# A decoder layer on eight cores: FFN2 in tiles of four blocks, mixer in tiles of two, twenty mixer norms made in FFN1, and the fold of FFN2's down weights in memory of the DMA descriptor scratch

## Chip, cores and metric

One Trainium2 chip, all 8 cores. Each core works on half a sequence of 8192 tokens by itself; there is no communication. The metric is the device time of one execution in microseconds (us), on the slowest core.

## What is computed

```python
def reference(x, c, w_ada, ...):                      # x (4, 8192, 1024) float32
    mod = (silu(c) @ w_ada + b_ada).reshape(b, 9, 1024)   # shift, scale, gate for three sub-layers
    h = modulate(x, sh1, sc1)                         # LayerNorm without affine, times (1+scale), plus shift
    y = swiglu(h, ffn1_w_gate, ffn1_w_up, ffn1_w_down)    # hidden 2816
    x = layer_norm(ALPHA * x + 0.5 * g1 * y, ln1_g, ln1_b)
    h = modulate(x, sh2, sc2)
    y = token_mix(h, w_in, attn_sinks, pool_w_mix, pool_scale, w_out)
    x = layer_norm(ALPHA * x + g2 * y, ln2_g, ln2_b)
    h = modulate(x, sh3, sc3)
    y = swiglu(h, ffn2_w_gate, ffn2_w_up, ffn2_w_down)
    return layer_norm(ALPHA * x + 0.5 * g3 * y, ln3_g, ln3_b)
```

`token_mix` projects to 1280 columns (q of 8 heads of 64, k and v of 2 heads, 512 columns for pooling), attends in a window of 128 tokens with a sink logit per head, averages over the last 2, 4, 8 and 16 tokens in four groups, and projects back with `w_out`.

## The kernel before

A core has 33 blocks of 128 tokens: block 0 is the halo, blocks 1 to 32 its own. The work is written as strands (generators), and a planner, `Weave`, weaves them into five instruction streams before the program is built: at each step it takes the strand whose next instruction can start first by the planner's own times, ties by rank. The engines then run their streams strictly in this order. So a stream's order is fixed, and an instruction that waits holds all behind it on its engine.

**FFN1** (`gateup1`, `gate_and_up`, `p_gateup1`, L532; `p_down1`, L736) runs over 11 tiles of three blocks (384 tokens). All its weights stay in memory as bf16: `wgu` from G on (90112 bytes a partition), `wd1` from W on. A gate group and an up group of eight matmuls each fill a PSUM bank of the ring `FB` (four banks); ScalarE takes silu (L541), VectorE multiplies (`v_gated`, L550) into `aT`. Tiles 9 and 10 run together and share the weights. `p_down1` adds a block's two halves to x (`v_add`, L641), `tail1` makes the LayerNorm (`v_affine`: bn_stats L652, gamma pass L662, beta pass L668; GpSimd's power -0.5, `o_pow`, L339) and stores x1 to DRAM (`s_store`, L675).

**Mixer** (`mixer`, `pre_mix`, `p_proj`, `p_attend`): `pre_mix` fetches x1 again, makes the norm (`layer_stats`, L322; ScalarE `a_normal`, L347) and transposes it, on TensorE for the first tiles (`p_transpose`, L367; evacuated by `a_evac`, L389, and `v_evac`, L407), by DMA for the others (`by_dma`, `s_transpose`). `p_proj` makes q (L1392), k (L1403), v (L1416), `p_attend` the rest of a block (L1502 to L1565). Tiles of three blocks. The mixer's tiles are woven between the end of FFN1 and FFN2.

**FFN2** (`ffn2`; gate and up L1767, down L1802) runs over the same tiles of three blocks, 10 of them and one of two. Its weights don't fit, so `s_stream` fetches all of them again for every tile, in blocks of up to 1 MB, from bf16 copies in DRAM (`scr_gu`, `scr_d`) into the ring `WR` of six slots (`ring2`; one at G + 81920, four from W on, one at A1). The swish is a tanh on ScalarE (L1717) and two VectorE passes (`v_swish2`, L1724, and `v_gated2`, L1735); the second writes `aTs[0]` at A0. The slots `XH`, which hold x of blocks 30 and 31 at the end of FFN1, lie in this memory, so the first `v_gated2` waits until both blocks' x1 are stored.

**Background work in FFN1** (rank 3): the products of silu(c) with `w_ada` (`s_ada`, `v_ada`, L1062, 48 steps through two buffers), folding the gates into `w_out` (`s_wout`, L1119) and into FFN2's down weights (`s_down2`, `v_down2`, L1178, three lanes), and 16 casts of weights to bf16 by GpSimd's own DMA queue (`o_casts`, L1196).

## Time and profile before

| | |
|---|---|
| median of 3 runs | 2266.4 us (2265.08 to 2267.6) |
| span of the profiled execution (slowest core) | 2263.8 us; its own time isn't on the page, the median lies 2.6 us above the span |
| spans of the eight cores | 2255.4 to 2263.8 us |
| TensorE matmuls | 13200, busy 97% of the span |
| VectorE, ScalarE, GpSimd | busy 64%, 28%, 9% |
| read from and written to HBM | 385 and 56 MB |

"Busy" is time in which at least one of the engine's instructions ran; matmuls overlap, so the time of one is the distance between starts in a dense stretch, not the mean duration on the page. A row such as `L532 PE MATMUL ... x3840 | 630.7, 327 | 5.3 <-DVE` has the instructions of one line, their busy time, the mean of one in ns, and the idle time ahead of them with what ended it.

### The profile page before, as it was taken

To read this page: it belongs to the slowest core of one execution; us is meant where nothing else is said; L and a number is where in the kernel's file an instruction comes from. 1 tells how busy PE (TensorE), PEld (TensorE's weight loads), DVE (VectorE), ACT (ScalarE), POOL (GpSimd) and SP (SyncE) were. 2 spreads that over 40 slices of the span, in tenths; PEclk is the share of its full clock that TensorE was granted. 3 is DMA by queue.
4 is the path that set the end of the run, shared out by engine and by line. 5 is a ranking of instruction groups with operands and counts; after the bars stand their busy time and mean duration, and the time that the engine had idled before them with its cause. 6 is when DMAs were issued, how large, how long until landed. Compare 5 with 4: busy or idle time off the path is not lost.

```text
span 2263.8 us, 39440 instructions; the slowest of 8 cores (2255.4 to 2263.8 us)
## 1 busy us (share of the span) xinstructions
PE 2200.0 (97%) x13200; PEld 1230.6 (54%) x13200; DVE 1449.3 (64%) x2935; ACT 634.5 (28%) x1457; POOL 198.4 (9%) x217
## 2 busy tenths in 40 slices
PE   1999999999999999999999999999999999999998
PEld 1554555555555556645555555555555555555556
DVE  5565454654655652377858685868586858696754
ACT  2421212212112122323333323332333242423211
POOL 0001210110100010001001010101010100010100
PEclk9999999999999999999999999999999999999999
DMA  9975999887436532054778566756665666565667
GB/s 301 331 248 171 183 170 202 202 179 181 133 133 203 179 103 84 1 187 136 242 178 248 165 233 177 251 168 226 194 238 168 225 202 230 156 232 165 235 202 245
DMA packets 206533, 436.07 MB, mean 193 GB/s; under 512 B 110720, under 2 KB 132992, under 8 KB 184832
## 3 DMA queue, kind: packets, MB, share of 16 engines
q1 hardware_dynamic: 171344, 417.64, 58.5%
q0 software_dynamic: 33696, 14.62, 5.6%
q8 instruction: 111, 1.82, 0.3%
q10 hardware_dynamic: 1296, 1.29, 0.2%
q14 instruction: 86, 0.70, 0.1%
HBM read 385.33 MB, written 56.10 MB: 195 GB/s over the span
## 4 chain that ended last, share of the span: by engine, by line
PE 91%; DMA 6%; DVE 1%; SPq 1%; issue 1%; ACT 0%; DVEq 0%; POOL 0%; ACTq 0%; POOLq 0%
PE ps L1767 27%; PE ps L532 24%; PE ps L1802 13%; PE ps L736 11%; PE ps L1416 3%; PE ps L1392 2%; PE ps L1565 2%; PE ps L1562 2%; DMA t_arena<-ffn_w_gu 2%; DMA t_arena<-w_ada_t 1%; PE ps L711 1%; DMA scr_x<-t_arena 1%; DMA t_arena<-x_c 1%; PE ps L1530 1%; PE ps L1502 1%
## 5 line engine op out<-in xcount | busy, mean ns | idle before, releaser
L532 PE MATMUL ps<-t_arena 128*128 128x384 bf16 x3840 | 630.7, 327 | 5.3 <-DVE t_arena L550 4.0
L1767 PE MATMUL ps<-t_arena 128*128 128x384 bf16 (+1 forms) x3872 | 625.3, 322 | 0.0
L532 PEld LDWEIGHTS ps<-t_arena 128*128 128x128 bf16 x3840 | 375.2, 98 | 257.2 <-issue 10.9
L1767 PEld LDWEIGHTS ps<-t_arena 128*128 128x128 bf16 x3872 | 376.5, 98 | 232.0 <-issue 3.7
L339 POOL TENSOR_TENSOR t_stt<-t_stt,t_mhalf 128x1 f32<-128x1 f32 x193 | 177.9, 923 | 2009.4 <-DVE t_stt L328 1005.4
L550 DVE TENSOR_TENSOR t_arena<-ps,t_sg 128x384 bf16<-128x384 f32 x242 | 134.5, 557 | 293.1 <-PE ps L532 269.3
L1802 PE MATMUL ps<-t_arena 128*128 128x512 bf16 x1408 | 312.6, 379 | 0.0
L736 PE MATMUL ps<-t_arena 128*128 128x512 bf16 x1320 | 289.0, 379 | 0.9 <-DVE t_arena L641 0.9
L541 ACT ACTIVATE t_sg<-ps 128x384 bf16<-128x384 f32 x242 | 117.6, 489 | 522.7 <-PE ps L532 519.3
L1717 ACT ACTIVATE t_arena<-ps 128x384 f32<-128x384 f32 (+1 forms) x242 | 116.6, 482 | 454.9 <-PE ps L1767 453.5
L641 DVE TENSOR_TENSOR t_arena<-ps,t_arena 128x512 f32<-128x512 f32 x194 | 132.7, 688 | 169.9 <-PE ps L736 71.2
L1802 PEld LDWEIGHTS ps<-t_arena 128*128 128x128 bf16 x1408 | 135.2, 98 | 160.6 <-issue 4.6
L736 PEld LDWEIGHTS ps<-t_arena 128*128 128x128 bf16 x1320 | 128.3, 98 | 154.2 <-issue 2.5
L1724 DVE SCALAR_TENSOR_TENSOR t_arena<-t_arena,ps 128x384 bf16<-128x384 f32 (+1 forms) x242 | 130.3, 539 | 105.7 <-ACT t_arena L1717 102.9
L347 ACT ACTIVATE t_arena<-t_arena,t_stt 128x1024 bf16<-128x1024 f32 x98 | 120.8, 1238 | 145.5 <-DVE t_stt L331 142.1
L1735 DVE TENSOR_TENSOR t_arena<-ps,t_arena 128x384 bf16<-128x384 f32 (+1 forms) x242 | 131.0, 542 | 22.8 <-PE ps L1767 15.8
L322 DVE BATCH_NORM_STATS2 t_stt<-t_arena 128x6 f32<-128x512 f32 x196 | 129.1, 677 | 9.1 <-DMA t_arena<-x_c 9.1
L652 DVE BATCH_NORM_STATS2 t_stt<-t_arena 128x6 f32<-128x512 f32 x190 | 125.0, 681 | 5.1 <-DVE t_arena L641 3.6
L668 DVE SCALAR_TENSOR_TENSOR t_arena<-t_arena,t_stt 128x1024 f32<-128x1024 f32 x95 | 121.4, 1278 | 8.3 <-POOL t_stt L339 7.4
L662 DVE SCALAR_TENSOR_TENSOR t_arena<-t_arena,t_stt 128x1024 f32<-128x1024 f32 x95 | 121.2, 1276 | 0.0
L1686 ACT ACTIVATE t_arena<-ps,t_att_s 128x128 f32<-128x128 f32 x256 | 90.5, 366 | 94.8 <-DVE t_att_s L1630 92.1
L431 ACT ACTIVATE t_arena<-t_arena,t_msc 128x384 bf16<-128x384 bf16 (+1 forms) x108 | 66.4, 688 | 73.5 <-DMA t_arena<-t_arena 73.5
(100 smaller groups left out, 1412.1 us busy)
## 6 DMA issues: line engine op xcount, KB each, us to landing
...
```

Source lines behind the costliest of these rows:

```text
L322: dve.bn_stats(out=st.ap[:, h * 6:h * 6 + 6], in_=src[:, h * 512:(h + 1) * 512]).then_inc(v_ln.sem, v_ln.up((key, h), 0.69))
L339: pool.tensor_tensor(out=st[:, 14:15], in0=st[:, 14:15], in1=mhalf[:, 0:1], op=ALU.pow).then_inc(o_rstd.sem, o_rstd.up(key, 1.0))
L532: ins = pe.matmul(bk.f[:, 0:384], lhsT=w[:, kc, which, s2 * 128:(s2 + 1) * 128], rhs=hT.ap[:, kc, 0:384], start=(kc == 0), stop=(kc == 7))
L550: dve.tensor_tensor(out=aT[:, fc, 0:384], in0=bu.f[:, 0:384], in1=sg.ap[:, 0:384], op=ALU.mult).then_inc(v_act.sem, v_act.up(("a1", t, fc) ...
L641: dve.tensor_tensor(out=v, in0=bk.f[:], in1=v, op=ALU.add).then_inc(v_res.sem, v_res.up((key, h), 0.69))
L652: dve.bn_stats(out=st.ap[:, h * 6:h * 6 + 6], in_=x.ap[:, h * 512:(h + 1) * 512]).then_inc(v_ln.sem, v_ln.up((key, h), 0.69))
L668: dve.scalar_tensor_tensor(out=x.ap, in0=x.ap, scalar=st.ap[:, 14:15], in1=lnt[1].ap, op0=ALU.mult, op1=ALU.add).then_inc(v_beta.sem, v_be ...
L736: ins = pe.matmul(bk.f[:], lhsT=aT[:, fc, b * 128:(b + 1) * 128], rhs=wd1[fc][:, h * 512:(h + 1) * 512], start=(fc == 0), stop=(fc == NFC ...
L1724: dve.scalar_tensor_tensor(out=wt.ap[:, 0:T], in0=th.ap[:, 0:T], scalar=1.0, in1=bg.f[:, 0:T], op0=ALU.add, op1=ALU.mult).then_inc(v_swi.s ...
L1735: dve.tensor_tensor(out=aTs[0][:, fc, 0:T], in0=bu.f[:, 0:T], in1=wt.ap[:, 0:T], op=ALU.mult).then_inc(v_act.sem, v_act.up(("a2", t, fc), ...
L1767: ins = pe.matmul(bk.f[:, 0:T], lhsT=wv[:, kc, gu, s2 * 128:(s2 + 1) * 128], rhs=hTs[0].ap[:, kc, 0:T], start=(kc == 0), stop=(kc == 7))
L1802: ins = pe.matmul(bk.f[:], lhsT=aTs[0][:, fc, b * 128:(b + 1) * 128], rhs=wv[:, i, :], start=(fc == 0), stop=(fc == NFC - 1))
```

## The change

- FFN2 runs in 8 tiles of four blocks (512 tokens), the mixer in 16 tiles of two (256). `hTf` is FFN2's transposed input (H0, 8 x 512), `aTf` its hidden activations (from A0 on). The weight ring has five slots.
- Blocks 7 to 26: the mixer's norm is made right behind x1 in FFN1 (`next_norm`), stored as bf16 (`scr_n2`), and the mixer's transposing DMA reads it from DRAM (`turned`). The fetch of x1 for it goes.
- Transposing DMAs are issued block by block (`normal_in_place`), each as soon as its norm is there.
- x1 of blocks 28 to 32: ScalarE makes the norm and GpSimd the gamma and beta passes (`o_affine`), not VectorE.
- The descriptor scratch of GpSimd's DMAs shrinks from its default of 16384 bytes a partition to 4096. The freed memory (E0) holds the gate row and one lane of the down fold, later two more x slots and two more norm slots.
- Background: four buffers for the `w_ada` products, in the order 8, 5, 3, 4, 6, 7; down fold in two lanes, the first beside the products; `w_out` last.
- New homes: x of block 29 in `XE` (H0), of block 32 in `XG` (G + 81920), x1 of blocks 3 and 4 for the mixer in `XM` (one at G + 86016). The weight slot at G + 81920 opens only behind these (`open_first`).

```diff
-    nc = bass.Bass("TRN2", target_bir_lowering=False)
+    nc = bass.Bass("TRN2", target_bir_lowering=False, dynamic_dma_scratch_size=4096)
...
+        def normal_in_place(rank, tag, i, key, src, hT, gate=()):
+
+            n2 = yield from NR.take()
+            spawn(rank, a_normal(key, n2.ap, src, n2.freed))
+            yield from until((a_norm, key), *gate)
+            yield from s_transpose(tag, i, n2.ap, (a_norm, key), n2.land, hT)
+            NR.give(n2, (n2.land, (tag, i)))
...
+        def o_affine(key, x, lnt, i):
+            yield POOL, (a_norm, key), (lnt[0].land, ("ln", i))
+            POOL.wait_ge(lnt[0].land, ("ln", i))
+            POOL.wait_ge(a_norm, key)
+            pool.tensor_tensor(out=x.ap, in0=x.ap, in1=lnt[0].ap, op=ALU.mult).then_inc(o_aff.sem, o_aff.up((key, "gamma"), 2.6))
...
+        EARLY = range(7, 27)
+
+        def next_norm(gb, x, done):
+
+            key = ("n2", gb)
+            layer_stats(2, key, x.ap, done, LN_EPS)
+            n2 = yield from NR.take()
+            spawn(2, a_normal(key, n2.ap, x.ap, n2.freed))
+            yield SP, (a_norm, key)
+            SP.wait_ge(a_norm, key)
+            sp.dma_start(out=rows(scr_n2, gb), in_=n2.ap).then_inc(n2.land.sem, n2.land.up(("sn2", gb), SP, 262144))
...
+        FIRST_POOL = 28
...
-        ORDER = [5, 3, 4, 6, 7, 8]
+        ORDER = [8, 5, 3, 4, 6, 7]
...
-                [Slot(view(A1, [4096]), wlands[5])]
...
-        THR = Ring([Slot(view(A1 + 12288 + i * 1536, [384], F32)) for i in range(2)])
-        WTR = Ring([Slot(view(A1 + 15360 + i * 768, [384])) for i in range(2)])
-        m_tiles = [[3 * i + 1, 3 * i + 2, 3 * i + 3] for i in range(10)] + [[31, 32]]
-        NT2 = len(m_tiles)
+        aTf = view(A0, [NFC, 512])
+        THR = Ring([Slot(view(A0 + 22528 + i * 2048, [512], F32)) for i in range(2)])
+        WTR = Ring([Slot(view(A0 + 26624 + i * 1024, [512])) for i in range(2)])
+        m_tiles = [[2 * i + 1, 2 * i + 2] for i in range(16)]
+        f_tiles = [[4 * i + 1, 4 * i + 2, 4 * i + 3, 4 * i + 4] for i in range(8)]
+        NTM, NT2 = len(m_tiles), len(f_tiles)
...
         def open_memory():
             yield from until(s9(10))
-            ring2[0].freed = [s9(10)]
-            WR.give(ring2[0], s9(10))
+            NR.give(n2_more, s9(7))
             last = (p_ffn, ("d1", 32, 1, 1))
             yield from until(last)
+            spawn(2, open_first())
             for w in ring2[1:]:
                 WR.give(w, last)
...
+        def open_first():
+            while ("x1", 32) not in STORED:
+                yield None
+            yield from until((a_norm, ("n2", 3)), (a_norm, ("n2", 4)))
+            WR.give(ring2[0], (STORED["x1", 32], ("x1", 32)), (a_norm, ("n2", 3)), (a_norm, ("n2", 4)))
...
+            def turned(i, gb):
+                while ("n2", gb) not in STORED:
+                    yield None
+                yield from s_transpose(("t2", t), i, rows(scr_n2, gb), (STORED["n2", gb], ("sn2", gb)), m_lands[i], hT_of(t))
```

Three places of the new order follow. First TensorE, from the mixer's last block before FFN1's end into FFN2. Before (L736 is FFN1's down, L367 transposes, L1392, L1403 and L1416 q, k and v, L1767 FFN2's gate and up):

```order
L736 MATMUL ps<-t_arena 128x512 x77
L367 MATMUL ps<-t_ident_bf,t_arena 128x128 x24
L736 MATMUL ps<-t_arena 128x512 x22
L1392 MATMUL ps<-t_arena 128x384 x32
L1403 MATMUL ps<-t_arena 128x384 x8
L1416 MATMUL ps<-t_arena 128x320 x16
L736 MATMUL ps<-t_arena 128x512 x11
L1416 MATMUL ps<-t_arena 128x320 x16
L367 MATMUL ps<-t_ident_bf,t_arena 128x128 x6
...
L1767 MATMUL ps<-t_arena 128x384 x32
```

After the change (L811 is the down, L371 transposes, L1883 FFN2's gate and up, L1495 q):

```order
L1668 MATMUL ps<-t_arena 128x512 x4
L811 MATMUL ps<-t_arena 128x512 x55
L371 MATMUL ps<-t_ident_bf,t_arena 128x128 x32
L1883 MATMUL ps<-t_arena 128x512 x120
L371 MATMUL ps<-t_ident_bf,t_arena 128x128 x16
L1883 MATMUL ps<-t_arena 128x512 x16
L1495 MATMUL ps<-t_arena 128x256 x32
```

The projections that stood between the last down matmuls and FFN2 come some 15 groups later; only 32 transposes are left there.

Second SyncE's queue around the last down matmul (`p_ffn`). Before (L675 stores x1 of blocks 30, 31 and then 32; L1322 streams weights):

```order
L675 DMA scr_x<-t_arena 128x1024 [waits v_beta] x2
L1322 DMA t_arena<-scr_gu 128x4096 [waits p_ffn,d_cast6]
L1322 DMA t_arena<-scr_gu 128x4096 [waits d_cast7]
L1322 DMA t_arena<-scr_gu 128x4096 [waits d_cast8]
L1322 DMA t_arena<-scr_gu 128x4096 [waits d_cast9]
L1322 DMA t_arena<-scr_gu 128x4096 [waits d_cast10]
L473 DMA t_arena<-scr_x 128x1024 [waits a_norm]
L675 DMA scr_x<-t_arena 128x1024 [waits v_beta]
```

After (L714 stores x1: block 30 first, then 31 and 32 as x2; L1404 streams weights):

```order
L714 DMA scr_x<-t_arena 128x1024 [waits o_aff]
L1404 DMA t_arena<-scr_gu 128x4096 [waits p_ffn,d_cast5]
L1404 DMA t_arena<-scr_gu 128x4096 [waits d_cast6]
L1404 DMA t_arena<-scr_gu 128x4096 [waits d_cast7]
L1404 DMA t_arena<-scr_gu 128x4096 [waits d_cast8]
L492 DMA t_arena<-scr_x 128x1024
L492 DMA t_arena<-scr_x 128x1024 [waits d_xt0]
L714 DMA scr_x<-t_arena 128x1024 [waits o_aff] x2
```

The first weight block (`d_cast5`) now waits for the last down matmul, and block 31's store has moved behind four weight blocks and two fetches.

Third VectorE after the change, where FFN2's first gated product (L1849) stands (L670 adds the last down half; L326 and L335 are norm statistics and their last step; L411 evacuates transposes; L1838 is the swish pass; `d_xh0`, `d_xh1` are the stores of blocks 30 and 31):

```order
L670 TENSOR_TENSOR t_arena<-ps,t_arena 128x512 [waits p_ffn]
L335 TENSOR_SCALAR t_stt<-t_stt 128x1 [waits o_rstd]
L326 BN_STATS t_stt<-t_arena 128x6 [waits v_res,a_norm]
L326 BN_STATS t_stt<-t_arena 128x6
L335 TENSOR_SCALAR t_stt<-t_stt 128x1 [waits o_rstd]
...
L411 TENSOR_SCALAR t_arena<-ps,t_msc 128x512 [waits d_h0,v_dot,p_tr]
...
L1838 SCALAR_TENSOR_TENSOR t_arena<-t_arena,ps 128x512 [waits a_tanh] x2
L1849 TENSOR_TENSOR t_arena<-ps,t_arena 128x512 [waits d_xh0,d_xh1,p_ffn,v_swi]
```

Before, one swish pass stood ahead of the first product; now two do. The second L335 is that of block 4's norm, which FFN2's first tile needs: it stands behind the add of the last down half.

## Rows read from the trace of the kernel before

**Rows 1.** The page: busy time of the engines, share of the span, instructions.

```profile
PE 2200.0 (97%) x13200; PEld 1230.6 (54%) x13200; DVE 1449.3 (64%) x2935; ACT 634.5 (28%) x1457; POOL 198.4 (9%) x217
```

**Rows 2.** TensorE's waits in the whole span: us in total, times, longest.

```profile
PE ps L598 <- ACT t_arena L389: 27.1, 1, 27.1
...
PE ps L532 <- DVE t_arena L550: 4.0, 3, 2.2
```

**Rows 3.** Timeline of TensorE, the last tile of two blocks.

```profile
2198.84 38.65 PE L1767 MATMUL ps<-t_arena 128*128 128x256 bf16 x352
2237.32 19.16 PE L1802 MATMUL ps<-t_arena 128*128 128x512 bf16 x88
```

**Rows 4.** Busy time by window: PE, PEld, DVE, ACT, POOL; then PEclk, DMA share, GB/s.

```profile
1062.00:1066.00 4.00, 2.90 (x32) 1.94 (x30) 3.07 (x6) 1.67 (x3) 0.87 (x1) 1.00 0.98 332
1066.00:1070.00 4.00, 3.21 (x16) 1.52 (x15) 3.19 (x9) 0.06 (x1) 0.00 (x0) 0.66 1.03 293
350.00:400.00 50.00, 47.77 (x254) 25.17 (x252) 25.55 (x47) 10.04 (x17) 4.15 (x4) 0.97 1.02 214
1100.00:1400.00 300.00, 300.00 (x1829) 167.00 (x1828) 213.94 (x460) 101.85 (x249) 27.13 (x33) 1.00 0.66 201
```

**Rows 5.** VectorE's waits, 230 to 520 us.

```profile
DVE t_arena L1119 <- DMA t_arena<-w_out_l: 3.8, 1, 3.8
```

**Rows 6.** Timeline of TensorE at the change to FFN2: start, us, line, [idle before].

```profile
1024.21 16.78 PE L736 MATMUL ps<-t_arena 128*128 128x512 bf16 x77
1040.83 1.50 PE L367 MATMUL ps<-t_ident_bf,t_arena 128*128 128x128 bf16 x24
...
1057.96 2.34 PE L1416 MATMUL ps<-t_arena 128*128 128x320 bf16 x16
...
1060.98 2.33 PE L1416 MATMUL ps<-t_arena 128*128 128x320 bf16 x16 [0.34 <-ACT t_arena L1465]
...
1065.24 0.49 PE L367 MATMUL ps<-t_ident_bf,t_arena 128*128 128x128 bf16 x6 [0.76 <-DVE t_arena L407]
...
1066.86 0.39 PE L1502 MATMUL ps<-t_arena 64*128 64x256 bf16 x4 [0.79 <-DVE t_arena L407]
...
1090.20 1.46 PE L1767 MATMUL ps<-t_arena 128*128 128x384 bf16 x8
1091.50 1.03 PE L1562 MATMUL ps<-t_arena 128*128 128x512 bf16 x4
```

**Rows 7.** The page's groups: line, engine, operation, count, busy us, mean ns of one.

```profile
L641 DVE TENSOR_TENSOR t_arena<-ps,t_arena 128x512 f32<-128x512 f32 x194 | 132.7, 688 | 169.9 <-PE ps L736 71.2
...
L652 DVE BATCH_NORM_STATS2 t_stt<-t_arena 128x6 f32<-128x512 f32 x190 | 125.0, 681 | 5.1 <-DVE t_arena L641 3.6
...
L347 ACT ACTIVATE t_arena<-t_arena,t_stt 128x1024 bf16<-128x1024 f32 x98 | 120.8, 1238 | 145.5 <-DVE t_stt L331 142.1
```

**Rows 8.** Timeline of SyncE's queue behind the last down matmul.

```profile
1058.26 3.79 SPq L1322 DMA_DIRECT2D t_arena<-scr_gu  x5
1062.15 0.40 SPq L473 DMA_DIRECT2D t_arena<-scr_x  x1
1064.40 0.32 SPq L675 DMA_DIRECT2D scr_x<-t_arena  x1
```

**Rows 9.** The five weight blocks (L1322), then the store at 1064.40 (L675): issue to landing.

```profile
DMA to landing us min/median/max: 6.6/14.1/18.4
...
DMA to landing us min/median/max: 18.3/18.3/18.3
```

**Rows 10.** Timeline of ScalarE's evacuations (L389) of transposes, near 1041 us.

```profile
1041.42 2.36 ACT L389 ACTIVATE t_arena<-ps,t_msc 128x384 bf16<-128x384 bf16 x4 [2.64 <-PE ps L367]
```

**Rows 11.** Timeline of GpSimd's power operation (L339), around the change to FFN2.

```profile
1046.37 1.45 POOL L339 TENSOR_TENSOR t_stt<-t_stt,t_mhalf 128x1 f32<-128x1 f32 x1 [4.44 <-DVE t_stt L658]
1050.15 0.55 POOL L339 TENSOR_TENSOR t_stt<-t_stt,t_mhalf 128x1 f32<-128x1 f32 x1 [2.33 <-DVE t_stt L328]
```

**Rows 12.** The 16 casts (L1196): issue to landing.

```profile
DMA to landing us min/median/max: 17.0/28.4/36.1
```

More of the change, by code:

```diff
@@ L1069, in v_ada @@
                     spawn(3, p_gate_row(sec))
[L1070 to L1080 removed]
+                    if sec == 8:
+                        spawn(3, a_gate_row(8, gate3, 0.25 / ALPHA))
+                        for ln in range(2):
+                            spawn(3, s_down2(ln))
+                            spawn(3, v_down2(ln))
+                    else:
+                        spawn(3, a_gate_row(5, gate2, 1.0 / ALPHA, DOTS_OVER))
+            spawn(3, s_wout())
         WO = {}
@@ L1104, in v_wout @@
             for c in range(8):
[L1105 removed]
+                yield from until((fst.land, ("wo", c)), (a_fold, ("row", 5, 1)), *([(fout.land, ("wo", c - 1))] if c else [(p_fold, "wmix")]))
                 if c >= 4:
@@ L1197, in o_casts @@
                 t0 += nb / 90e3
-        n2_own = [Slot(view(A1 + i * 2048, [1024])) for i in range(3)]
         def ffn1():
@@ L1343, in hT_of, with s_pre2 @@
         def hT_of(t):
-            return hTm0 if t <= 0 else hTs[1]
-        def s_pre2(gb):
-            x = yield from XR.take()
+            return hTm0 if t <= 0 else hTm
+        def s_pre2(gb, ring):
+            x = yield from ring.take()
             yield from until((STORED["x1", gb], ("x1", gb)))
@@ L1350, in s_pre2 @@
             PRE["n2", gb] = x
+        m_lands = [land(f"turn{i}") for i in range(2)]
         def pre_mix(t, blocks, gate):
@@ L1707, in pre_ffn2 @@
                 spawn(1, one(i, gb))
+            if by_dma(("t3", t)):
+                yield from until((p_ffn, ("gu2", t - 1, NFC - 1, 1)))
+                modulated(("t3", t), len(blocks), hTf, 2)
+                return
+            yield from until(*[(v_beta, ("x2", gb)) for gb in blocks])
             n2s.extend((yield from take_n2(len(blocks))))
             yield from until(*[(a_norm, k) for k in keys])
-            transposes(1, ("t3", t), n2s, keys, hTs[0], 2, NR)
+            while ("x1", 29) not in STORED:
+                yield None
+            hTf.freed = [s9(10), (STORED["x1", 29], ("x1", 29)), (a_norm, ("n2", 3)), (a_norm, ("n2", 4))]
+            transposes(1, ("t3", t), n2s, keys, hTf, 2, NR)
         def a_tanh2(t, fc, T, bg, th):
@@ L1891, in mixer @@
             yield from p_proj(-1, [0], False)
-            for t in range(NT2):
+            for t in range(NTM):
                 if t == 0:
@@ L1910, in ln_rows3 @@
         def ln_rows3():
-            yield from until(*[(v_beta, ("x1", gb)) for gb in range(NB_ALL)])
-            yield from s_norm_rows(ln3, 2, *[(v_beta, ("x1", gb)) for gb in range(NB_ALL)])
+            used = [(v_beta, ("x1", FIRST_POOL - 1)), (o_aff, ("x1", NB_ALL - 1))]
+            yield from until(*used)
+            yield from s_norm_rows(ln3, 2, *used)
         spawn(0, v_init())
```

355 lines of the change are left out of this document (203 added, 152 removed).

## The prediction

> **What bounds the kernel now.** I read the shares of busy time first, then TensorE's waits, then its timeline where FFN1 gives way to FFN2, then SyncE's DMAs there. The reader is to see four things.
>
> TensorE is busy for 2200.0 of 2263.8 us [rows 1]. Some 45 us of the rest lie before its first dense stretch (27.1 of them in one wait [rows 2]), and neither is touched. After the last matmul come 7.3 us: the last 88 matmuls start at 2237.32 [rows 3] and take 19.2. Only about 11 us of waits are spread between. In the middle of FFN2 TensorE has no idle at all, 300.00 of 300.00 us, at full clock and with 0.66 of the DMA engines' time used [rows 4]. So less weight traffic there, or less VectorE work, buys nothing by itself; what counts is the number of matmuls and the few places where TensorE waits.
>
> Such places are two. In FFN1 three waits for VectorE's gated product make 4.0 us [rows 2]; 2.2 of them lie between 350 and 400 us, where the clock drops too (mean 0.97 over 50 us, so 1.7 us lost) [rows 4]. VectorE works in order, and stood 3.8 us behind a late block of w_out [rows 5] and then behind a late dot, while the gated product behind it held PSUM banks. At the change from FFN1 to FFN2 the last down matmul ends at 1057.96; I call this T0. Waits of 0.34 (twice), 0.76 and 0.79 follow, 2.2 us in all, and the clock is at its lower level for part of 1066 to 1070 (mean 0.66), which costs another 1.7 [rows 4, 6]. FFN2's first group has its weights in memory by then: the first block of the stream was fetched before T0. Lost there now: 3.9 us.
>
> **The sum, part by part.** *Matmuls.* 77 of 512 columns take 16.62 us, 215.8 ns each; 8 of 384 take 1.30, 162.5 ns [rows 6]; 352 of 256 take 38.48, 109.3 ns [rows 3]. Gate and up in FFN2 were 3520 x 162.5 ns + 352 x 109.3 ns = 610.5 us and become 2816 x 215.8 ns = 607.7: -2.8. Three sweeps of the weights fewer, at -0, because no TensorE wait in FFN2 ends on a weight. Mixer q and k were 400 at 162.5 ns and 40 at 109.3 ns, 69.4 us, and become 640 at 109.3 ns, 70.0: +0.6. FFN2's first tile needs 32 transposes of 128 x 128 on TensorE, not 24: 24 took 1.50 us [rows 6], so +0.4. Matmuls in all: -1.8.
>
> *Moved norms.* Twenty mixer norms (two bn_stats of 0.68 us each [rows 7], three small VectorE operations, one ScalarE pass of 1.24 us [rows 7], one 256 KB store, one transpose now read from DRAM) leave FFN2, where they cost no TensorE time, for FFN1, where VectorE is about half busy (25.55 of 50 us [rows 4]). Both ways 0, as long as that idle VectorE time covers them. If it fails, the gated products come late, and TensorE stops once its four banks of 1.3 us each are full.
>
> *Down fold and dots.* Same number, other order, other memory; w_out now comes after the casts. The stalls can go (2.2 and 1.7 for the clock, and some small ones), and the dots, four in flight instead of two beside a fold of w_down, can make another. Bounds -5 and +5; I take 0, since the DMA engines are full there, 1.02 [rows 4], and nothing leaves that stretch but w_out.
>
> *The change to FFN2* is the largest term. The new order has nothing between the last down matmul and FFN2's first tile but the 32 transposes; before, q, k and v of a mixer tile stood there. And all weight slots are now freed by the last down matmul or later, since the first slot's memory holds x. (a) Weights: issued 0.3 us after T0 [rows 8], the first of five blocks landed 6.6 us later [rows 9]: T0+6.9. (b) The norm of block 4: its last VectorE step stands, in order, behind the add that waits for T0 and two bn_stats: 0.69 + 1.36 + 0.2, so T0+2.3, ScalarE 1.24 [rows 7], T0+3.6. ScalarE's four evacuations took 2.36 us at 384 columns [rows 10], 3.1 at 512, which with 0.2 for block 4's first transposes makes T0+6.9 as well. So the first group, 8 x 215.8 ns = 1.73 us, ends at T0+8.7. (c) VectorE's first gated product waits for the store of x1 of blocks 30 and 31 out of the memory that it overwrites. Before, that store was queued ahead of the weights. Now block 31's stands behind four weight blocks and two fetches. What that costs a row shows: the store at 1064.40, behind five blocks and a fetch (6.3 MB), landed 18.3 us later, at T0+24.7 [rows 8, 9]. Ahead of block 31's are 5.2 MB, with itself 5.8: at the same rate T0+22.8, at the 332 GB/s of 1062 to 1066 us [rows 4], from T0+2.3 on, T0+19.7. The product takes some 0.6 more. With four banks, and two swish passes that run ahead of the product, TensorE can do six groups until then. They end at T0+17.4, or at T0+19.1 with the clock's drop of 1.7 us, which an idle of 5 us makes near certain where 2.2 us sufficed. The store comes later than either, so it sets the end: TensorE goes on at T0+20.3 to T0+23.4, with 1.9 us of transposes and 10.4 of groups done. Lost are 8.0 to 11.1 us, in the middle 9.6, against 3.9 now: **+5.7**, bounds +4.1 and +7.2.
>
> *x1 of blocks 28 to 32 on GpSimd.* No row has such a pass. The nearest is VectorE over 1024 columns in two bn_stats, 1.36 us [rows 7], as the lower bound; 4.5 us is the upper, where two passes a block still fit between blocks 9.5 us apart. Block 31's norm pass ends near T0+2.2, so its store can be issued at T0+5 to T0+11, while the weights ahead of it move until T0+18: 0. They also touch VectorE. The power operation on GpSimd takes 0.55 us beside bn_stats, and 1.45 when VectorE starts a pass with two operands in SBUF just before it [rows 11]: the two exclude each other for a pass.
>
> The Trainium skill, "SBUF — State Buffer", section "SBUF: two separate sides", states the rule: GpSimd and a VectorE instruction with two SBUF inputs take a shared port pair as an exclusive lock, for the whole instruction. The rows agree, and the rule speaks against this part, because now VectorE would be the one that waits; it makes a rival below. "GPSIMD Engine Reference", section 3.1, has 4497 ns for 2048 columns, by which I estimate 2.3 us for one pass, and the sum stays as it is.
>
> *Last tile.* Four blocks now, so four half-blocks of 4.75 us follow each other at the end while VectorE needs about 4.9 for each of two full tails. +0.5 (0 to 2).
>
> Sum: -1.8 + 5.7 + 0.5 = +4.4. The profiled execution's span would go from 2263.8 to 2268.2. The median of the runs shown, 2266.4, is 2.6 above that span, which I keep: 2270.8, given as **2271.0 us**.
>
> **Rivals.**
> *A, faster:* the store of block 31 slips in among the weights on the sixteen engines, not behind them, and costs nothing. Then the change to FFN2 loses 6.9 - 1.9 = 5.0 us of idle and 1.7 for the clock, +2.8. And FFN1's stalls go: -3.9 for the one above with its clock, and 2.4 of smaller ones. 2266.4 - 1.8 + 2.8 + 0.5 - 6.3 = 2261.6; 2259.4 if the clock holds and the end costs nothing. For it: w_out leaves the casts. Against: the 18.3 us row.
> *B, slower: ring of descriptors.* It has 4096 bytes a partition, a quarter. A cast lands 17.0 to 36.1 us after its issue [rows 12], the code issues one per 23 us, and at one place three now stand together. If the ring can't hold those in flight, GpSimd stands in its queue, with the powers behind it, then VectorE, then TensorE. Each time costs 36 - 23 - 5.2 (four banks) = 8 us; two make 2271 + 16 = 2287. Before nothing of the kind shows, but the ring was four times as long.
> *C, slower: the port.* Block 4's two affine passes on VectorE each wait for a GpSimd pass of 1.4 to 4.5 us. (b) has 1.2 to 4.3 us of slack until the store (T0+20.3 to 23.4 against T0+19.1), so two waits of 1.4 hardly count and two of 4.5 add 5 to 8: 2276 to 2279.
> *D: transposes from DRAM are slower* than those from SBUF. The mixer's plan leaves 9 us for them; at two more in ten tiles, 2291. That the change doesn't do what it says shows as this too: a queue that runs late brings the norms back no gain.
>
> **How the numbers follow.** No change, within what a measurement of this kernel can tell, is 2261.9 to 2270.9 us (0.2%). My forecast case, 2263 to 2277 (the bounds of the change to FFN2, of FFN1 and of the end), has 0.61; it straddles 2270.9. A 0.14, B 0.10, C 0.10, D 0.05. Faster: A's 0.14 and 0.01 of the forecast's edge, 0.15. Same: 0.33 of the forecast. Slower: its other 0.27, and B, C and D, 0.52. The range 2262 to 2282 leaves out half or more of A, and most of B and D, some 0.2.
>
> **What would show it.** In the new profile: TensorE idle of about 5 us before the first 512-column gate group, ended by the weights or the evacuation, then idle of 1 to 5 us some six groups later, ended by VectorE's gated product, which itself waits for the store; one or two drops of the clock there; 2816 matmuls near 216 ns; no idle in mid FFN2. Wrong if TensorE passes T0 without idle, if FFN1 has idle of over 10 us (B), if GpSimd's cast issues show gaps with powers behind them, or if idle stands ahead of mixer projections (D).

## The result, and the profile after

The changed kernel takes 2318.0 us (2312.2 to 2320.0) beside 2265.7 of the kernel before: ratio 1.0222, 95% interval 1.0205 to 1.0238. That is 2.2% slower, far above the 2271 forecast and outside its range. The profiled execution has a span of 2313.9 us, 50.1 more than before. One execution of four, 2704.9 us, had a whole die at a mean clock of 0.82 to 0.83; such executions count in the medians, not in the brackets and ratios, while falls of the clock on a single pair of cores, told of below, stay in.

First the page's busy times and TensorE's waits in the whole span (us in total, times, longest), which answer to [rows 1, 2]:

```profile
PE 2206.7 (95%) x12352; PEld 1149.5 (50%) x12352; DVE 1430.0 (62%) x2808; ACT 636.7 (28%) x1429; POOL 223.5 (10%) x227
...
PE ps L624 <- ACT t_arena L393: 26.6, 1, 26.6
PE ps L371 <- ACT t_arena L351: 22.5, 4, 15.4
PE ps L558 <- DVE t_arena L670: 15.7, 3, 11.9
PE ps L558 <- DVE t_arena L576: 14.2, 5, 9.7
PE ps L558 <- ACT t_sg L567: 9.1, 4, 7.9
PE ps L558 <- DVE t_arena L454: 3.9, 1, 3.9
PE ps L1883 <- DVE t_arena L1849: 3.8, 1, 3.8
```

TensorE is busy 6.7 us longer and idle 43.4 longer. Nearly all the idle is new in FFN1: its gate and up matmuls (L558, before L532) wait 42.9 us by these rows, where three waits made 4.0 [rows 2], and their 3840 matmuls are busy 636.6 us, not 630.7. Busy time by window (columns as in [rows 4]) shows it, and the clock:

```profile
250.00:300.00 50.00, 42.14 (x246) 24.45 (x245) 22.12 (x49) 12.04 (x20) 6.03 (x7) 0.90 0.80 161
300.00:350.00 50.00, 38.10 (x196) 18.75 (x195) 26.36 (x45) 5.06 (x9) 5.64 (x5) 0.90 0.87 176
...
1104.00:1108.00 4.00, 2.25 (x22) 2.28 (x23) 1.22 (x6) 2.69 (x3) 4.00 (x3) 0.50 0.84 309
1108.00:1112.00 4.00, 4.00 (x21) 2.05 (x19) 1.51 (x4) 2.88 (x4) 1.41 (x2) 0.64 1.05 379
...
1124.00:1128.00 4.00, 3.90 (x11) 1.46 (x12) 1.83 (x3) 0.60 (x1) 0.00 (x0) 0.57 0.98 324
```

What do they wait for? VectorE, and VectorE waits for GpSimd's powers. Its waits from 250 to 550 us:

```profile
DVE t_arena L697 <- POOL t_stt L343: 38.8, 5, 15.3
DVE t_stt L335 <- POOL t_stt L343: 22.6, 5, 10.5
```

Before, the first of these was 2.3 us from 230 to 600 us. GpSimd itself has nothing to compute. Its timeline holds casts (L1260) and, right behind, powers (L343):

```profile
389.17 1.09 POOL L1260 DMA_DIRECT2D scr_gu<-ffn_w_gu  x1 [10.81 <-issue]
390.28 0.56 POOL L343 TENSOR_TENSOR t_stt<-t_stt,t_mhalf 128x1 f32<-128x1 f32 x1
417.09 1.10 POOL L1260 DMA_DIRECT2D scr_gu<-ffn_w_gu  x1 [26.25 <-issue]
...
446.87 1.09 POOL L1260 DMA_DIRECT2D scr_gu<-ffn_w_gu  x1 [14.46 <-issue]
447.98 0.56 POOL L343 TENSOR_TENSOR t_stt<-t_stt,t_mhalf 128x1 f32<-128x1 f32 x1
```

Issue to landing of the casts of 389.17 and 417.09:

```profile
DMA to landing us min/median/max: 27.6/27.6/27.6
...
DMA to landing us min/median/max: 29.5/29.5/29.5
```

389.17 + 27.6 = 416.8, and the next cast is issued at 417.09; 417.09 + 29.5 = 446.6, and the next at 446.87. So it is for all 15 casts behind the first: each is issued 0.26 to 0.40 us after the one ahead has landed. "issue" in the brackets is GpSimd standing, 216.5 us over the 15. Before, no cast had such a wait and two or three were in flight. The effect, 0.7 and 3.5 us later, on VectorE and on TensorE:

```profile
448.72 1.28 DVE L697 SCALAR_TENSOR_TENSOR t_arena<-t_arena,t_stt 128x1024 f32<-128x1024 f32 x1 [11.07 <-POOL t_stt L343]
...
451.47 0.80 PE L558 MATMUL ps<-t_arena 128*128 128x384 bf16 x2 [9.72 <-DVE t_arena L576]
```

VectorE's beta pass stood 11.07 us behind a power that stood behind a cast; the gated product (L576) behind the beta pass held TensorE's banks. TensorE's wait names VectorE; the reason is two queues away.

The Trainium skill, "DMA: Bandwidth & Descriptors", section "SWDGE vs HWDGE vs iDMA", places the rings of these descriptors in a carve-out of SBUF and says that only one software queue is allocated. The trace agrees: with a smaller carve-out the next cast stands 15 times out of 15, and the page of the profile lists one software queue.

At the change to FFN2, TensorE's timeline (L811 down, L371 transposes, L1883 gate and up), then SyncE's queue, the landing of the store at 1109.19, and GpSimd's beta pass (L709) that this store waits for:

```profile
1089.06 12.03 PE L811 MATMUL ps<-t_arena 128*128 128x512 bf16 x55
1100.93 0.33 PE L371 MATMUL ps<-t_ident_bf,t_arena 128*128 128x128 bf16 x3
1105.76 3.25 PE L371 MATMUL ps<-t_ident_bf,t_arena 128*128 128x128 bf16 x29 [4.50 <-ACT t_arena L351]
1108.80 11.54 PE L1883 MATMUL ps<-t_arena 128*128 128x512 bf16 x48
1124.10 17.39 PE L1883 MATMUL ps<-t_arena 128*128 128x512 bf16 x72 [3.76 <-DVE t_arena L1849]
```

```profile
1101.23 2.86 SPq L1404 DMA_DIRECT2D t_arena<-scr_gu  x4
1104.14 1.36 SPq L492 DMA_DIRECT2D t_arena<-scr_x  x2
1109.19 0.32 SPq L714 DMA_DIRECT2D scr_x<-t_arena  x1
...
DMA to landing us min/median/max: 13.8/13.8/13.8
...
1106.77 2.35 POOL L709 TENSOR_TENSOR t_arena<-t_arena 128x1024 f32<-128x1024 f32 x1
```

T0 is 1100.9 here. The first wait ends on ScalarE's pass for block 4's norm (L351), ahead of the transposes, and not on the weights or the evacuation: TensorE goes on at T0+4.8, while the first weight block lands at T0+7.3, before the first group starts at T0+7.9. The beta pass ends at 1109.12 and the store is issued at 1109.19, T0+8.3, inside the forecast's T0+5 to T0+11. It lands at 1123.0, T0+22.1, and six groups (48 matmuls) are done by then, as forecast. Two waits, 8.3 us, and low clock behind each.

### The profile page after: what moved, and what is told of

Read it like the earlier page. It is cut to its first block, busy times and chain, and to the rows that moved or that the text cites. A ratio compares the mean times of both kernels' runs of the same rounds, so it can differ in the third digit from the quotient of the medians.

```text
span 2313.9 us, 37076 instructions; the slowest of 8 cores (2290.6 to 2313.9 us)
## 1 busy us (share of the span) xinstructions
PE 2206.7 (95%) x12352; PEld 1149.5 (50%) x12352; DVE 1430.0 (62%) x2808; ACT 636.7 (28%) x1429; POOL 223.5 (10%) x227
## 3 DMA queue, kind: packets, MB, share of 16 engines
q1 hardware_dynamic: 162944, 360.23, 50.1%
## 4 chain that ended last, share of the span: by engine, by line
PE 81%; issue 8%; DMA 5%; SPq 2%; DVE 2%; POOL 1%; ACT 0%; DVEq 0%; POOLq 0%; ACTq 0%
PE ps L1883 26%; PE ps L558 19%; PE ps L1915 13%; PE ps L811 9%; PE ps L1519 3%; DMA t_arena<-ffn_w_gu 3%; PE ps L1495 2%; PE ps L1668 2%; PE ps L1665 2%; PE ps L779 1%; PE ps L1605 1%; PE ps L1633 1%; POOL t_stt L343 1%; SPq L879 1%; PE ps L1506 1%
## 5 line engine op out<-in xcount | busy, mean ns | idle before, releaser
L558 PE MATMUL ps<-t_arena 128*128 128x384 bf16 x3840 | 636.6, 329 | 43.4 <-DVE t_arena L670 15.7
L1883 PE MATMUL ps<-t_arena 128*128 128x512 bf16 x2816 | 623.3, 381 | 3.8 <-DVE t_arena L1849 3.8
L558 PEld LDWEIGHTS ps<-t_arena 128*128 128x128 bf16 x3840 | 376.5, 98 | 300.3 <-issue 56.6
L1883 PEld LDWEIGHTS ps<-t_arena 128*128 128x128 bf16 x2816 | 272.6, 98 | 330.5 <-issue 13.9
L343 POOL TENSOR_TENSOR t_stt<-t_stt,t_mhalf 128x1 f32<-128x1 f32 x193 | 178.6, 926 | 1852.9 <-DVE t_stt L687 1054.8
L1915 PE MATMUL ps<-t_arena 128*128 128x512 bf16 x1408 | 310.1, 379 | 0.0
L576 DVE TENSOR_TENSOR t_arena<-ps,t_sg 128x384 bf16<-128x384 f32 x242 | 134.4, 556 | 266.0 <-PE ps L558 245.8
L811 PE MATMUL ps<-t_arena 128*128 128x512 bf16 x1320 | 289.5, 379 | 0.9 <-DVE t_arena L670 0.9
L670 DVE TENSOR_TENSOR t_arena<-ps,t_arena 128x512 f32<-128x512 f32 x194 | 132.4, 688 | 237.9 <-PE ps L1915 112.7
L1831 ACT ACTIVATE t_arena<-ps 128x512 f32<-128x512 f32 x176 | 105.1, 597 | 450.6 <-PE ps L1883 450.4
L1915 PEld LDWEIGHTS ps<-t_arena 128*128 128x128 bf16 x1408 | 136.6, 98 | 161.7 <-issue 1.5
L811 PEld LDWEIGHTS ps<-t_arena 128*128 128x128 bf16 x1320 | 128.1, 98 | 153.2 <-issue 2.7
L1838 DVE SCALAR_TENSOR_TENSOR t_arena<-t_arena,ps 128x512 bf16<-128x512 f32 x176 | 120.4, 684 | 109.4 <-ACT t_arena L1831 108.1
L351 ACT ACTIVATE t_arena<-t_arena,t_stt 128x1024 bf16<-128x1024 f32 (+1 forms) x103 | 127.0, 1239 | 194.5 <-DVE t_stt L335 192.4
L1849 DVE TENSOR_TENSOR t_arena<-ps,t_arena 128x512 bf16<-128x512 f32 x176 | 121.3, 690 | 50.1 <-PE ps L1883 40.0
L697 DVE SCALAR_TENSOR_TENSOR t_arena<-t_arena,t_stt 128x1024 f32<-128x1024 f32 x90 | 119.1, 1324 | 51.2 <-POOL t_stt L343 50.7
L326 DVE BATCH_NORM_STATS2 t_stt<-t_arena 128x6 f32<-128x512 f32 x206 | 135.4, 677 | 9.8 <-DMA t_arena<-x_c 8.8
L691 DVE SCALAR_TENSOR_TENSOR t_arena<-t_arena,t_stt 128x1024 f32<-128x1024 f32 x90 | 115.9, 1287 | 0.2 <-issue 0.2
L441 ACT ACTIVATE t_arena<-t_arena,t_msc 128x256 bf16<-128x256 bf16 (+2 forms) x112 | 67.3, 675 | 142.3 <-DMA t_arena<-t_arena 112.2
```

Source lines behind the costliest of these rows:

```text
L326: dve.bn_stats(out=st.ap[:, h * 6:h * 6 + 6], in_=src[:, h * 512:(h + 1) * 512]).then_inc(v_ln.sem, v_ln.up((key, h), 0.69))
L343: pool.tensor_tensor(out=st[:, 14:15], in0=st[:, 14:15], in1=mhalf[:, 0:1], op=ALU.pow).then_inc(o_rstd.sem, o_rstd.up(key, 1.0))
L351: act.activation(out=out, in_=src, func=AF.Identity, scale=st.ap[:, 14:15], bias=st.ap[:, 15:16]).then_inc(a_norm.sem, a_norm.up(key, 1.24))
L558: ins = pe.matmul(bk.f[:, 0:384], lhsT=w[:, kc, which, s2 * 128:(s2 + 1) * 128], rhs=hT.ap[:, kc, 0:384], start=(kc == 0), stop=(kc == 7))
L576: dve.tensor_tensor(out=aT[:, fc, 0:384], in0=bu.f[:, 0:384], in1=sg.ap[:, 0:384], op=ALU.mult).then_inc(v_act.sem, v_act.up(("a1", t, fc) ...
L670: dve.tensor_tensor(out=v, in0=bk.f[:], in1=v, op=ALU.add).then_inc(v_res.sem, v_res.up((key, h), 0.69))
```

## The experiments

Thirteen kernels in 17 runs, on several chips. The medians are over all runs of a kernel; the ratio to the kernel before on the same chip is the better number between kernels of different jobs. "Spread" means casts further apart in the planned order.

| label | what it is | median us | ratio to before, 95% |
|---|---|---|---|
| b_s4 | before, scratch 4096 | 2283.5 | 1.0039 (1.0009 to 1.0069) |
| b_s8 | before, scratch 8192 | 2272.6 | 0.9999 (0.9966 to 1.0031) |
| a_pace | changed, casts spread | 2287.0 | 1.0057 (1.003 to 1.0084) |
| a_xh | a_pace, x of 30, 31 elsewhere | 2280.2 | 1.0026 (0.9992 to 1.0059) |
| a_noearly | changed, no moved norms | 2334.2 | 1.0281 (1.0263 to 1.0299) |
| a_w0 | a_xh, first weight slot early | 2277.0 | 1.0071 (1.0036 to 1.0107) |
| a_dve | a_xh, no GpSimd passes | 2284.2 | 1.0071 (1.0058 to 1.0083) |
| a_late | a_xh, down fold late | 2289.7 | 1.0096 (1.0081 to 1.0111) |
| a_latefast | changed, down fold late | 2296.0 | 1.0132 (1.0117 to 1.0148) |
| a_pacelate | a_pace, down fold late | 2294.4 | 1.0127 (1.0109 to 1.0146) |
| a_late_w0 | a_w0, down fold late | 2264.2 | 0.9986 (0.9977 to 0.9995) |
| a_cover | a_late_w0, mixer tile 3's projections at T0 | 2264.8 | 0.9986 (0.9977 to 0.9996) |
| a_early5 | a_cover, norms of 5 and 6 early | 2258.8 | 0.9965 (0.9951 to 0.998) |

**Is it the scratch?** b_s4 and b_s8 change one number of the kernel before, to 4096 and 8192; b_s4's edit:

```diff
-    nc = bass.Bass("TRN2", target_bir_lowering=False)
+    nc = bass.Bass("TRN2", target_bir_lowering=False, dynamic_dma_scratch_size=4096)
```

> The kernel before, with nothing changed but the descriptor scratch, 4096 bytes and not 16384. Theory (ring): the scratch holds the descriptors of one cast only; GpSimd stands at each next cast until the last has landed, the powers behind it come late, VectorE waits for them and TensorE stops once its four banks are full. Then every cast is issued within 0.5 us of the landing of the one ahead, TensorE waits 25 to 50 us in all between 230 and 600 us, and the time is 2295 to 2320 us. Rival (load): the stalls of FFN1 after the change come from what was added there, the norms of 20 blocks and four product fetches in flight. Then this kernel does as before, 2262 to 2269 us, with casts still issued in pairs.

> The kernel before with 8192 bytes of descriptor scratch. Ring theory: two casts fit, three or four don't. The casts before came in pairs with 20 to 45 us between pairs, so few stand: TensorE's waits between 230 and 600 us grow by 0 to 12 us, time 2264 to 2280 us. Were it no matter of how many casts fit but of something that any smaller scratch does, it would cost as much as 4096 bytes. Load theory: 2262 to 2269.

The mechanism came as expected: GpSimd's timeline in b_s4 is that of the changed kernel,

```profile
360.09 1.10 POOL L1196 DMA_DIRECT2D scr_gu<-ffn_w_gu  x1 [27.89 <-issue]
385.78 1.09 POOL L1196 DMA_DIRECT2D scr_gu<-ffn_w_gu  x1 [17.81 <-issue]
```

where the first lands at 360.1 + 25.4 = 385.5. But TensorE's waits from 230 to 600 us were 13.7 us on this core and 3.2 to 13.7 over the eight, not 25 to 50, and the kernel lost 9 us by the ratio (13 by the medians), 2283.5 us where I expected 2295 to 2320. So the ring alone doesn't explain 50 us. With 8192 bytes casts ran in twos and threes again, nothing stood, and no change in time shows (ratio 0.9999).

**Does GpSimd's standing cost what the changed kernel lost?** a_pace:

```diff
-                t0 += nb / 90e3
+                t0 += nb / 55e3
```

> The changed kernel with the casts 38 us apart in the planned order and not 23 (1 MB ones 19, not 12). Ring theory: a cast lands 26 to 32 us after its issue, so it has left the ring before the next is issued; GpSimd hardly stands, and of the 47 us between 230 and 600 us (idle and lower clock) over 35 go. Time 2266 to 2280 us. Load theory: the norms and product fetches are as before, so FFN1 still loses 30 us or more; 2300 to 2320 us.

31 us came back by the medians, 37 by the ratios, short of what I expected (2287, not 2266 to 2280). GpSimd still stands 82.1 us ahead of nine casts, not 216.5 ahead of 15. A larger scratch in the changed kernel wasn't run, as its memory is in use, so 37 us is what spreading gave back; that the scratch causes it rests on b_s4's timeline and on the waits below. What is left in FFN1 has another cause. TensorE's waits in the whole span of a_pace, VectorE's from 230 to 900 us, and the fetches of x from 440 to 600 us (count, KB, median us to landing):

```profile
PE ps L558 <- DVE t_arena L670: 12.2, 5, 3.8
...
DVE t_arena L454 <- DMA t_arena<-t_arena: 21.0, 4, 10.1
DVE t_stt L335 <- POOL t_stt L343: 6.3, 9, 0.8
...
t_arena<-x_c SPq DMA_DIRECT2D x9, 512.0 KB, 15.9
```

No wait for a power is over 0.8 us now. VectorE waits for DMA transposes instead, 10.1 us once, with the adds (L670) that empty the down matmuls' banks behind. In that window x takes 15.9 us to land and a transpose 13.1, where before they took 6.3 and 4.7.

**Is that the fold beside the products?** a_late holds the first lane of the down fold back, a_latefast does it without anything else, a_pacelate with spread casts only:

```diff
-            return [(a_fold, ("row", 8, 1))] + ([DOTS_OVER] if ln else [])
+            return [(a_fold, ("row", 8, 1)), DOTS_OVER]
```

> As the kernel with spread casts and x of 30 and 31 in freed memory, with the first lane of the down fold held back until the products of silu(c) are over, as the second is. Theory: what FFN1 still loses (12 to 15 us of waits from 440 to 600 us) comes from DMA engines that are full (1.03) with fetches for products, folds and casts, so x for the next tile and its transposes land late (x 15.9 us, not 6.3), VectorE waits 21 us for transposes and the down matmuls' banks come free late. With less put in flight at once, 5 us or more of those waits go: 2268 to 2276 us. Rival: it only moves the load on, into 600 to 900 us, and the time stays within 3 us.

> The changed kernel with its casts 23 us apart, and the first lane of the down fold held back until the products are over; nothing else. Question: is the ring's cost so high in the changed kernel (about 33 us given back by spread casts, 13 us paid by the kernel before for the same scratch) because of what runs beside it? If the fold beside the products is what makes it so, FFN1's loss between 230 and 600 us (47 us of idle and clock on the profiled core) falls to 15 to 30 us here; 2290 to 2305 us. If the four product fetches in flight are, it stays: 2312 to 2325 us. GpSimd's casts are still issued one by one, each on the landing of the last, in either case.

> The changed kernel with spread casts and the down fold after the products; its memory is as changed. It closes the square of those two: neither 2318, spread casts alone 2287, late fold alone 2296. If the two causes add up (31 and 22 us) it would be 2265; the first wait at the change to FFN2 (4 us), the second for the store (4 to 5 us) and their drops of the clock stay, so cores whose clock doesn't fall for long come to 2262 to 2270 us, with no wait over 2 us in FFN1. Rival: each alone already took most of one common loss, then 2275 to 2285.

In a_late TensorE's waits went as expected and the time did not (2289.7 us, not 2268 to 2276). The waits from 230 to 700 us were 0.7 us on core 2, and six cores had spans of 2255 to 2263 us, but two had this (cores, then core 4's windows):

```profile
core 4: 2286.0 us, clock 0.985
core 5: 2286.6 us, clock 0.984
```

```profile
1100.00:1150.00 50.00, 50.00 (x282) 26.20 (x281) 29.06 (x64) 17.80 (x59) 1.47 (x2) 0.81 0.33 99
```

No wait lies in these windows, yet for some 150 us, from 1060 on, the mean clock is 0.81 to 0.83: some 28 us for a pair of cores, and the slowest core is the metric. a_pacelate has the same (one pair or more in each run), its other cores 2259 to 2268 us. So by undisturbed cores the square closes, each against the kernel before of its own chip: changed +50 us; casts spread +13; fold late +30; both about +4.5 (span 2267.8 plus some 2, over 2265.5). The causes add up but for a fifth: each alone gives back 37 and 20 us, both together 46 and not 57. a_latefast came in its range with casts still one by one. So the fold makes the ring dearer, but only in part: spreading the casts gives back 37 us beside the early fold and some 25 beside the late one (+30 to +4.5), and the same scratch cost the kernel before 9. What makes up those 16 us (the four product fetches in flight are one candidate) no run separates.

**The moved norms.** a_noearly empties `EARLY`:

> The changed kernel (4096 bytes of scratch, casts 23 us apart as changed), with no mixer norm moved into FFN1: all norms of the mixer are made in FFN2 from x1 fetched again. The smaller scratch cost the kernel before about 13 us and the changed kernel some 33 us (what spreading the casts gave back). Theory: the extra powers, statistics and ScalarE passes of the moved norms stand in the queues behind a GpSimd that stands, so the same standing costs more; without them FFN1 loses 15 to 25 us less, 2293 to 2308 us. Rival: the difference comes from the four product fetches and the down fold beside them (DMA engines full); then FFN1 loses as much as in the changed kernel, 2310 to 2325.

Both missed, the theory in sign: without the moved norms it is 13 us slower (ratios; 16 by the medians). They are not the cause of the loss. GpSimd stands 254.8 us ahead of its casts there, not 216.5, and TensorE's waits in FFN1 are 47 us, not 43, of the kinds above; why the casts take longer in all without the norms stays open.

**The change to FFN2.** a_xh puts x of blocks 30 and 31 in E0, freed by the down fold:

```diff
-        XH = Ring([Slot(view(A0 + i * 4096, [1024], F32), land(f"xh{i}")) for i in range(2)])
+        XH = Ring([Slot(view(E0 + i * 4096, [1024], F32), land(f"xh{i}")) for i in range(2)])
...
-            freed = [(STORED["x1", 30], ("x1", 30)), (STORED["x1", 31], ("x1", 31))]
+            freed = [(p_ffn, ("d1", 32, 1, 1))]
```

(It also gives the two extra x slots in E0 out later, behind these blocks' stores.)

> As the kernel with spread casts, and x of blocks 30 and 31 in the memory freed by the down fold, not in that of FFN2's activations, so FFN2's first gated product waits for no store. If the prediction's account of the change to FFN2 holds, TensorE's wait of 3.8 us for that product goes, and with it one of two drops of the clock (1.4 to 1.7 us); the first wait, 4.5 us for block 4's norm, stays. 4 to 6 us faster than the kernel with spread casts. Rival: the weights behind the store are late as well and take its place: within 2 us of it.

7 us faster: the wait for the store went, with its drop of the clock, and only the 4.5 us ahead of the transposes stayed. a_w0 also moves x of block 32 (`XG`) to E0 + 8192, so that the first weight slot opens ahead of T0:

> As the kernel with spread casts and x of 30 and 31 in freed memory, and x of block 32 there too, so the first weight slot of FFN2 is filled before FFN1's last down matmul and not after it. Theory: the first group waits for block 4's norm (4.5 us) and not for the weights, which land some 7 us after that matmul, at about the same time, so it gains 0 to 2 us. Rival: the weights, four blocks at once, are the real limit of FFN2's first 20 us; then it gains 3 to 6 us.

Some 2 to 3 us below a_xh by the medians (on another chip, so near the limit of what can be told), the wait still 4.50: block 4's norm is what ends last. Four of its 12 runs had pairs of cores at 0.98, which is in the ratio. a_dve sets `FIRST_POOL` to 33:

> As the kernel with spread casts and x of 30 and 31 in freed memory, with gamma and beta of blocks 28 to 32 on VectorE again. Theory: GpSimd's passes took nothing from the critical path, or delayed VectorE's gamma and beta passes of other norms by the port (one of 1.28 us took 3.2 beside one), so moving them back changes the wait at the change to FFN2 by -1.5 to +3 us, since VectorE then has 5 x 2.56 us more to do just ahead of it. Within 4 us of that kernel.

A miss, 4 us slower by the medians and 10 by the ratios: TensorE's timeline now has two waits for norms ahead of the transposes, 11.9 us against 4.5,

```profile
1069.69 0.26 PE L371 MATMUL ps<-t_ident_bf,t_arena 128*128 128x128 bf16 x1 [7.32 <-ACT t_arena L351]
1074.55 3.25 PE L371 MATMUL ps<-t_ident_bf,t_arena 128*128 128x128 bf16 x29 [4.59 <-ACT t_arena L351]
```

so GpSimd's passes earn 4 us or more there. They do hold the port. GpSimd's five beta passes took 2.35 us at the median. Two of its passes (L705 gamma, L709 beta) and VectorE's two beside them, in the changed kernel:

```profile
1083.18 2.36 POOL L705 TENSOR_TENSOR t_arena<-t_arena 128x1024 f32<-128x1024 f32 x1 [2.21 <-ACT t_arena L351]
1087.00 2.35 POOL L709 TENSOR_TENSOR t_arena<-t_arena 128x1024 f32<-128x1024 f32 x1
...
1084.30 2.32 DVE L691 SCALAR_TENSOR_TENSOR t_arena<-t_arena,t_stt 128x1024 f32<-128x1024 f32 x1
1087.21 3.22 DVE L697 SCALAR_TENSOR_TENSOR t_arena<-t_arena,t_stt 128x1024 f32<-128x1024 f32 x1 [0.59 <-POOL t_stt L343]
```

1.28 us is usual for either. Each of VectorE's two ends 1.1 us after GpSimd's has ended (1085.54 and 1089.35). That agrees with the exclusive lock of the Trainium skill, "SBUF — State Buffer", section "SBUF: two separate sides". What it costs isn't shown. VectorE's next add (L670) starts at 1090.35, right behind the longer pass, and from 1098.60 on VectorE has no gap until the add behind T0, which starts at T0+0.7; that can be part of the 1 us by which block 4's norm was later than forecast.

**A version without these.** a_late_w0 joins late fold and early slot:

> Spread casts, x of blocks 30 to 32 in freed memory, first weight slot filled before FFN1's end, and the down fold after the products. The kernel with the late fold had no loss in FFN1 on any core, spans of 2255 to 2263 us, but pairs of cores at a mean clock of 0.985 and 28 us longer in each run, whose clock fell to 0.81 for some 150 us right behind the common wait of 4.2 us at the change to FFN2. If an early weight slot shortened that wait, the pairs would be hit less often; the wait is for block 4's norm, so I expect it unchanged: 2284 to 2292 us, cores not hit at 2254 to 2264 us.

2264.2 us, 20 below what I expected and 0.05 to 0.23% faster than the kernel before; its cores came as expected, but no pair fell on that chip. a_cover and a_early5 put work on the wait:

```diff
-                    gate = lambda t=t: ("kv", t - 1) in p_mix.at and h_ready(("t3", 0))
+                    gate = lambda t=t: ("kv", t - 1) in p_mix.at and (t == 2 or h_ready(("t3", 0)))
...
-        EARLY = range(7, 27)
+        EARLY = range(5, 27)
...
+                while t == 2 and ("d1", 32, 1, 1) not in p_ffn.at:
+                    yield None
                 yield from p_proj(t, m_tiles[t], True)
+                while t == 2 and ("gu2", 0, 0, 1) not in p_ffn.at:
+                    yield None
```

(The second edit and the wait for `d1` are a_early5's alone.)

> As the last kernel, and the projections of mixer tile 3 (blocks 5 and 6; 16 transposes and 72 matmuls, some 9.6 us) stand between FFN1's last down matmul and the transposes of FFN2's first tile, where the kernel before had those of its second tile. Theory: they cover the 4.5 us wait for block 4's norm; no wait over 1.5 us is left there, the clock stays up, and no pair of cores falls to 0.81: time 2258 to 2267 us, faster than the kernel before by 0 to 10 us. Rival: the norms of blocks 5 and 6 are late themselves, or the fall of a pair's clock needs no long wait; then pairs are still hit and it stays at 2285 to 2292.

> As the last kernel, and the norms of blocks 5 and 6 are made in FFN1 too and turned by DMA before its end, so mixer tile 3's 72 projection matmuls (8.8 us) are ready when FFN1's last down matmul ends. Theory: in the last kernel the wait only moved, from block 4's norm to those of 5 and 6 (3.8 us, and 1.7 for the clock). Here nothing late stands ahead of the projections, and block 4's norm (ready some 4 us after that matmul) is covered by them: no wait over 1 us and no drop of the clock there, 2257 to 2262 us, 3 to 6 us faster than the last kernel. Rival: 40 VectorE and ScalarE operations there are themselves the bound, and the wait moves behind the projections, to the evacuation of the 32 transposes: 2262 to 2266 us.

a_cover's time fell in the theory's range, but it is no faster than a_late_w0 (ratio 0.9986 for both), and the rival's reason shows: the wait had moved to the norms of 5 and 6,

```profile
1055.86 1.00 PE L371 MATMUL ps<-t_ident_bf,t_arena 128*128 128x128 bf16 x15 [3.79 <-ACT t_arena L351]
1057.45 5.17 PE L1499 MATMUL ps<-t_arena 128*128 128x256 bf16 x32 [0.59 <-ACT t_arena L393]
```

and in a_early5 it is gone (L1499, L1510 and L1523 are q, k and v, L1885 FFN2's gate and up):

```profile
1039.87 12.03 PE L811 MATMUL ps<-t_arena 128*128 128x512 bf16 x54
1051.74 3.66 PE L1499 MATMUL ps<-t_arena 128*128 128x256 bf16 x32
1055.23 1.04 PE L1510 MATMUL ps<-t_arena 128*128 128x256 bf16 x8
1056.11 4.51 PE L1523 MATMUL ps<-t_arena 128*128 128x320 bf16 x32
1060.45 1.95 PE L371 MATMUL ps<-t_ident_bf,t_arena 128*128 128x128 bf16 x32
1062.75 1.04 PE L1885 MATMUL ps<-t_arena 128*128 128x512 bf16 x4 [0.35 <-ACT t_arena L393]
```

2258.8 us, as expected, 0.2 to 0.5% faster than the kernel before, the best measured.

**The pairs.** Three kernels were run again, a_late_r and a_late_w0_r on one chip, a_early5_r and a_late_w0_r2 on another:

> The kernel with the late fold, spread casts and x of 30 and 31 in freed memory once more, beside the next one on the same chip. If the long fall of a pair's clock comes with this kernel, pairs are hit in most runs again, 2284 to 2292 us; if it came with the chip of that job, this one gives 2260 to 2268 us, as its undisturbed cores did (2255 to 2263).

> The same with the first weight slot filled early, once more, as the partner of the run before: 2262 to 2267 us if the early slot is what keeps the clock up or if the chip decides and this one is good; 2284 to 2292 us if the chip decides and this one isn't.

> The kernel without a wait at the change to FFN2 once more, beside the next one on the same chip. Theory: pairs of cores fall to a clock of 0.81 for some 150 us only behind a wait of 4 us or more that all cores have at about the same time, on some chips more than on others; this kernel has none over 1 us there, so no pair falls on any chip: 2254 to 2261 us in every undisturbed run. Rival: some chips let pairs fall without it; then 2280 to 2286 us as often as the partner is hit.

> The partner with the wait of 4.2 us at the change to FFN2: cores not hit at 2254 to 2264 us, and pairs hit (2284 to 2288 us) in none to most of the runs, by the chip.

On the first chip a_late had fallen pairs in 9 of 12 runs and a_late_w0 in 5 of 9 (median 2288.3, ratio 1.0081). The kernel before, with no wait over 0.8 us at the change, had no such pair there in the 14 runs of its ratio, nor in the 11 on the chip where a_late had them in four of five. On the second a_late_w0 had no run with a pair down alone (2264.4, 0.9984, 0.9974 to 0.9993), nor had a_early5 (2259.5, 0.9959, 0.9945 to 0.9974). So the early slot is not what held the clock in a_late_w0's first job; the chip, or something else that differs between jobs, was. The wait isn't enough either: a_pace and a_xh have the 4.5 us too, and none of their runs shows a pair at 0.985. Whether a kernel without the wait is safe on a chip that lets pairs fall is open: a_early5 had none in two jobs, but never ran on such a chip. That the wait sets the fall off is argued, not shown.

## Why the prediction was wrong

- **What bounds the kernel**: right, and the change left FFN2 as dense as forecast: 800.00 of 800.00 us busy from 1400 to 2200, with no wait in FFN2 after 1124. Nothing contradicts the term for matmuls, -1.8, though no run isolates it.
- **"Down fold and dots. Bounds -5 and +5; I take 0"** is the step that failed. FFN1 took 43 us of waits where it had 4, and 5.9 us more for the same gate and up matmuls. Two things make it up: GpSimd standing for the scratch (37 us came back in a_pace) and the fold beside the products (20 us came back in a_latefast), together 46. With FFN1's idle of over 10 us and powers behind the gaps of the casts, two of the named signs of being wrong came. I had named "four in flight instead of two beside a fold" and bounded it by a stall of the size seen before; with casts, products, fold and x at once, x landed in 15.9 us (a_pace) and VectorE, in order, stood for its transposes.
- **Rival B**, the ring, was the right mechanism down to its chain (cast, power, VectorE, TensorE), with a chance of 0.10 and a price of two times 8 us. I took it that a quarter of the ring might fail where three casts stand together. It held one; so the wait came at each of 15 casts, not at two. The bound that I left out was the lowest: one in flight, a cast per landing (10.2 to 31.8 us, median 25.3), all powers behind.
- **Moved norms, 0**: they are not the loss, by a_noearly; why their absence costs 13 us in the changed kernel is open.
- **The change to FFN2**: right in its end, the store, with TensorE going on at T0+23.2 (forecast 20.3 to 23.4) and 10.9 us lost till then (8.0 to 11.1). Not right in what ends the first wait: block 4's norm, whose ScalarE pass ended at T0+4.7 and not T0+3.6, ahead of 29 transposes. That cost nothing more, as the store came later anyway. The first drop of the clock lies inside those 10.9 us; a second one, behind the second wait, isn't in the sum and cost 1.7. With it +8.7, not +5.7, above its bound of 7.2.
- **GpSimd's passes, 0**: 2.35 us each. Better than 0 by a_dve; I hadn't asked what VectorE would do with the time. They aren't off the path: block 31's store, which ends the second wait, was issued 0.07 us after its beta pass. The two fetches queued ahead of it landed only 1.3 to 2.5 us before it, so an earlier issue may have gained little; no run tests that.
- **Last tile, +0.5**: 8.4 us after the last matmul (2305.5) and not 7.3: +1.1, within its 0 to 2.
- **Rivals A, C and D** didn't come: the store did cost a wait, the port lengthened two of VectorE's passes by 1.0 and 1.9 us, but TensorE went on inside the forecast's range, and no wait of TensorE in FFN2 ends on a transpose from DRAM.
